# Attention in pairs: the softmax division moved from GpSimd into the product that turns the probabilities

## The chip, the core and the metric

The kernel is one program on one NeuronCore of a Trainium2 chip. Five engines work from queues of their own: TensorE (PE in the profile, with its weight loads as PEld), VectorE (DVE), ScalarE (ACT), GpSimd (POOL) and SyncE (SP, which issues most DMAs). They meet only at semaphores. The metric is the device time of one execution in microseconds.

## The reference, cut to what matters

Two transformer blocks run one after the other on 512 tokens of width 1024. Most of the time goes to weights and experts; the change touches three attentions. The first block mixes a dilated attention (three groups of four heads) with a latent attention whose keys are selected by an index score; the second has a latent attention of eight heads:

```python
s = jnp.where(valid[:, :, None, :], s, -jnp.inf)
p = jax.nn.softmax(s, axis=-1)
return jnp.einsum('bqhk,bqkr->bqhr', p.astype(c_kv.dtype), ckv_sel)
```

All is fp32: softmax over the keys, division by the row's sum included, then the product with the values.

## The kernel before

`stage_attention_pairs` is called three times, as the stages "dil" (dilated), "dsa" (latent with selection) and "mla" (latent of the second block). Each stage is a block of its own: its engines start together and the next stage starts after it. A stage has a list of items. An item is one head and one block of 128 queries, with `size[n]` keys: 16 items of 768 in dil; 32 items each in dsa and mla, 8 of 128, then 8 of 256, 8 of 384, 8 of 512. Items go in pairs p = (2p, 2p+1), and each engine has its work written out by hand:

- TensorE, for each p: the scores of pair p, the turn of item 2p-2, the values of pair p-2, the turn of item 2p-1. A *turn* transposes the probabilities in chunks of 128 keys (6 chunks for 768 keys, 1 to 4 in the others), so that keys lie on the partitions, as the product with the values needs them.
- VectorE: `dil_neg`, the scores with mask and row minimum of the negated value, for both items; between or behind them a copy of an even item's turned result from PSUM to `prob_t`; then the reciprocals of both sums into `inverse`; then work that stands beside the attention (`beside`): one round of the key selection per pair in dil and in the first pairs of dsa, the splitting of the retention's output in every fourth pair of mla.
- GpSimd: it multiplies the 128 x `size` probabilities of every item but the last two with `inverse`, in place (line 1757). VectorE does it for the last two (line 1748).
- ScalarE: `exp` with the row sums, the copy of an odd item's turned result, and the copy of the values' result.

There are four buffers for `prob` (n % 4), one bank for turned results in dil and two in dsa and mla. A turn waits for the scaling of its item (line 1693), and for the copy that empties its bank. The scores of pair p wait until the `neg` of pair p-1 are done. TensorE's queue runs in order, so scores that stand behind a waiting turn wait with it. The turn's line is 1698 and the `mm` of scores and values is line 183.

Of the kernel before, what the change touches and what calls it, by code (L numbers as in the profile page):

```python
# [18 lines left out]
F32 = mybir.dt.float32  # L19
# [3 lines left out]
ALU = mybir.AluOpType  # L23
# [3 lines left out]
P = 128  # L27
# [154 lines left out]
def mm(nc, out, lhsT, rhs, start, stop):  # L182
    return nc.tensor.matmul(out, lhsT, rhs, start=start, stop=stop, skip_group_check=True)  # L183
# [1458 lines left out]
def stage_attention_pairs(nc, b, tag, items, width, scale, bias_in=None, beside=None, values_in=None):  # L1642

    N = len(items)
    NP = N // 2
    with ExitStack() as own:
        neg = own.enter_context(nc.sbuf_tensor(f"{tag}_neg", [P, 2, width], F32))
        prob = own.enter_context(nc.sbuf_tensor(f"{tag}_prob", [P, 4, width], F32))
        prob_t = own.enter_context(nc.sbuf_tensor(f"{tag}_prob_t", [P, 4, width], F32))
        neg_max = own.enter_context(nc.sbuf_tensor(f"{tag}_neg_max", [P, N], F32))  # L1650
        total = own.enter_context(nc.sbuf_tensor(f"{tag}_total", [P, N], F32))
        inverse = own.enter_context(nc.sbuf_tensor(f"{tag}_inverse", [P, N], F32))
        scores_up = b.sem(f"{tag}_pair_scores_up")
        biased = b.sem(f"{tag}_biased")
        exp_done = b.sem(f"{tag}_exp_done")
        inverted = b.sem(f"{tag}_inverted")
        scaled = b.sem(f"{tag}_scaled")
        scaled_last = b.sem(f"{tag}_scaled_last")
        prob_up = b.sem(f"{tag}_prob_turned")
        prob_out = [b.sem(f"{tag}_prob_t_out_{by}") for by in ("vector", "scalar")]  # L1660
        values_up = b.sem(f"{tag}_pair_values_up")
# [2 lines left out]
        size = [bias.shape[-1] for _p, bias, _v, _d in items]  # L1664
# [3 lines left out]
        def turn_ps(n):  # L1668
            at = 2048 + 512 * (n % turn_bufs)
            return flat[:, at:at + size[n]]  # L1670

        def score_ps(n):
            return flat[:, (n % 2) * 1024:(n % 2) * 1024 + size[n]]

        def value_ps(n):
            at = DV * (n % 2)
            return b.ps[at:at + DV, 6 + n % 2, 0:P]

        with nc.Block() as block:
            @block.tensor  # L1680
            def _(pe):
                ident = b.const("identity")

                def scores(p):
                    if p >= 1:
                        pe.wait_ge(biased, 2 * p)
                    for one, two in zip(items[2 * p][0], items[2 * p + 1][0]):
                        for n, (col, cols, lhsT, rhs) in ((2 * p, one), (2 * p + 1, two)):
                            ins = mm(nc, score_ps(n)[:, col:col + cols], lhsT, rhs, True, True)
                    ins.then_inc(scores_up, 1)  # L1690

                def turn(n):
                    pe.wait_ge(*((scaled, n + 1) if n < N - 2 else (scaled_last, n - N + 3)))
                    if n >= turn_bufs:
                        last = n - turn_bufs
                        pe.wait_ge(prob_out[last % 2], last // 2 + 1)
                    for k in range(size[n] // P):
                        ins = nc.tensor.transpose(turn_ps(n)[:, k * P:(k + 1) * P], prob[:, n % 4, k * P:(k + 1) * P], ident)
                    ins.then_inc(prob_up, 1)

                def values(p):
                    if values_in and p == 0:
                        pe.wait_ge(*values_in)
                    pe.wait_ge(prob_out[0], p + 1)
                    pe.wait_ge(prob_out[1], p + 1)
                    if p >= 1:
                        pe.wait_ge(value_out, 2 * p)
                    for k in range(size[2 * p] // P):
                        for n in (2 * p, 2 * p + 1):
                            ins = mm(nc, value_ps(n), items[n][2][k], prob_t[:, n % 4, k * P:(k + 1) * P], k == 0,  # L1710
                                     k == size[n] // P - 1)
                    ins.then_inc(values_up, 1)

                for p in range(NP + 2):
                    if p < NP:
                        scores(p)
                    if 0 <= p - 1 < NP:
                        turn(2 * p - 2)
                    if p >= 2:
                        values(p - 2)  # L1720
                    if 0 <= p - 1 < NP:
                        turn(2 * p - 1)

            @block.vector
            def _(dve):
                if bias_in:
                    dve.wait_ge(bias_in, 16)
                for p in range(NP + 1):
                    for n in (2 * p, 2 * p + 1):
                        if p < NP:  # L1730
                            dve.wait_ge(scores_up, p + 1)
                            if n >= 2:
                                dve.wait_ge(exp_done, n - 1)
                            nc.vector.tensor_tensor_reduce(neg[:, n % 2, 0:size[n]], score_ps(n), items[n][1], -scale, 3e38,
                                                           ALU.add, ALU.min, neg_max[:, n:n + 1]).then_inc(biased, 1)
                        if p >= 1 and n == 2 * p + turn_bufs - 1:
                            turned = 2 * p - 2
                            dve.wait_ge(prob_up, turned + 1)
                            if p >= 3:
                                dve.wait_ge(values_up, p - 2)  # L1740
                            nc.vector.tensor_copy(prob_t[:, turned % 4, 0:size[turned]], turn_ps(turned)).then_inc(prob_out[0], 1)
                    for n in (2 * p, 2 * p + 1):
                        if p < NP:
                            dve.wait_ge(exp_done, n + 1)
                            nc.vector.reciprocal(inverse[:, n:n + 1], total[:, n:n + 1]).then_inc(inverted, 1)
                            if n >= N - 2:
                                dve.wait_ge(inverted, n + 1)
                                nc.vector.tensor_scalar(prob[:, n % 4, 0:size[n]], prob[:, n % 4, 0:size[n]], inverse[:, n:n + 1],
                                                        None, ALU.mult).then_inc(scaled_last, 1)
                    if beside and p < NP:  # L1750
                        beside(dve, p)

            @block.gpsimd
            def _(pool):
                for n in range(N - 2):
                    pool.wait_ge(inverted, n + 1)
                    nc.gpsimd.tensor_scalar(prob[:, n % 4, 0:size[n]], prob[:, n % 4, 0:size[n]], inverse[:, n:n + 1], None,
                                            ALU.mult).then_inc(scaled, 1)

            @block.scalar  # L1760
            def _(act):
# [1785 lines left out]
```

## Time and profile before

| what | value |
|---|---|
| median of 3 runs | 2942.19 us (2941.84 to 2947.71) |
| the profiled execution | 2944.48 us, its span 2942.7 us |
| TensorE busy | 2796.5 us (95%) |
| VectorE busy | 2006.3 us (68%) |
| ScalarE busy | 1079.8 us (37%) |
| GpSimd busy | 953.6 us (32%) |
| mean granted clock of TensorE | 0.975 |

A share of busy time is an average over many stages with different limits. What a change in the three attentions is worth has to be read inside them: which instruction starts late there, and what it waited for. In the rows below, a time in front is the start from the beginning of the span; brackets hold the idle time of the engine before that instruction and what ended it.

### The profile page before, as it was taken

To read this page: it belongs to the slowest core of one execution; us is meant where nothing else is said; L and a number is where in the kernel's file an instruction comes from. 1 tells how busy PE (TensorE), PEld (TensorE's weight loads), DVE (VectorE), ACT (ScalarE), POOL (GpSimd) and SP (SyncE) were. 2 spreads that over 40 slices of the span, in tenths; PEclk is the share of its full clock that TensorE was granted. 3 is DMA by queue.
4 is the path that set the end of the run, shared out by engine and by line. 5 is a ranking of instruction groups with operands and counts; after the bars stand their busy time and mean duration, and the time that the engine had idled before them with its cause. 6 is when DMAs were issued, how large, how long until landed. Compare 5 with 4: busy or idle time off the path is not lost. (4 is left out here: it accounts for less than half of the span.)

```text
span 2942.7 us, 37320 instructions
## 1 busy us (share of the span) xinstructions
PE 2796.5 (95%) x14083; PEld 2353.5 (80%) x14083; DVE 2006.3 (68%) x3480; ACT 1079.8 (37%) x1594; POOL 953.6 (32%) x612
## 2 busy tenths in 40 slices
PE   7999989978998999999989899999999999999998
PEld 6787878755787778878656789998899998998776
DVE  7864354767425873346354499898699888998877
ACT  3222233344424222233244335555333333333333
POOL 0000003242210000000022247667677777775220
PEclk9999999998999999999989899999999999999999
DMA  8964313110232963623011235666988888888994
GB/s 283 285 222 118 102 57 104 51 51 22 79 101 88 307 220 86 129 72 100 12 33 51 82 128 174 193 200 192 353 327 316 327 327 310 339 316 318 352 353 182
DMA packets 306536, 541.68 MB, mean 184 GB/s; under 512 B 19288, under 2 KB 199868, under 8 KB 288700
## 3 DMA queue, kind: packets, MB, share of 16 engines
q1 hardware_dynamic: 212704, 376.67, 37.9%
q0 software_dynamic: 36864, 134.23, 12.4%
q10 hardware_dynamic: 56796, 28.45, 3.4%
q8 instruction: 112, 1.84, 0.3%
q14 instruction: 60, 0.49, 0.1%
HBM read 498.90 MB, written 38.82 MB: 183 GB/s over the span
## 5 line engine op out<-in xcount | busy, mean ns | idle before, releaser
L183 PE MATMUL ps<-query_h_hi,expert_u_hi 128*128 128x384 f32 (+1 forms) x1152 | 400.1, 347 | 2.2 <-DVE query_h_lo L843 2.2
L183 PE MATMUL ps<-query_h_lo,expert_u_hi 128*128 128x384 f32 (+1 forms) x1152 | 396.2, 344 | 0.0
L2368 POOL TENSOR_TENSOR expert_u_lo<-feat,expert_u_hi 128x1024 fp32r<-128x1024 f32 x142 | 350.0, 2465 | 114.7 <-ACT expert_u_hi L2630 113.2
L183 PE MATMUL ps<-expert_v_hi,expert_w_hi 128*128 128x512 f32 x768 | 303.4, 395 | 8.8 <-DVE expert_w_lo L2536 6.5
L183 PE MATMUL ps<-expert_v_hi,expert_w_lo 128*128 128x512 f32 x768 | 301.1, 392 | 0.0
L183 PE MATMUL ps<-expert_v_lo,expert_w_hi 128*128 128x512 f32 x768 | 300.7, 392 | 0.0
L2541 DVE TENSOR_TENSOR expert_v_lo<-peer_s,expert_v_hi 128x1024 fp32r<-128x1024 f32 x128 | 204.4, 1597 | 121.5 <-ACT expert_v_hi L2638 120.4
L183 PE MATMUL ps<-ffn_h_hi,ffn_w_hi 128*128 128x512 f32 x704 | 279.2, 397 | 4.3 <-DVE ffn_h_lo L523 2.0
L183 PE MATMUL ps<-ffn_h_hi,ffn_w_lo 128*128 128x512 f32 x704 | 275.3, 391 | 0.0
L183 PE MATMUL ps<-ffn_h_lo,ffn_w_hi 128*128 128x512 f32 x704 | 275.2, 391 | 0.0
L246 DVE TENSOR_TENSOR ffn_w_lo<-ffn_w_raw,ffn_w_hi 128x2048 fp32r<-128x2048 f32 x64 | 146.5, 2289 | 158.8 <-ACT ffn_w_hi L230 158.8
L2652 ACT ACTIVATE tok<-ps 128x384 f32<-128x384 f32 x128 | 63.2, 494 | 471.1 <-PE ps L183 471.0
L183 PE MATMUL ps<-query_h_hi,expert_u_lo 128*128 128x384 f32 (+1 forms) x1152 | 231.8, 341 | 0.1
L183 PEld LDWEIGHTS ps<-query_h_hi,expert_u_hi 128*128 128x128 f32 x1152 | 218.0, 189 | 10.6 <-issue 2.4
L183 PEld LDWEIGHTS ps<-query_h_lo,expert_u_hi 128*128 128x128 f32 x1152 | 217.7, 189 | 7.9
L3162 POOL TENSOR_TENSOR in_w_lo<-in_w_raw,in_w_hi 128x2048 fp32r<-128x2048 f32 (+2 forms) x12 | 46.0, 3833 | 522.2 <-ACT in_w_hi L230 522.2
L183 PEld LDWEIGHTS ps<-query_h_hi,expert_u_lo 128*128 128x128 f32 x1152 | 203.7, 188 | 5.5 <-POOL expert_u_lo L2368 0.4
L1327 POOL COPY mla_k<-latents 128x256 f32<-128x256 f32 x4 | 1.4, 402 | 613.1 <-POOLq L1602 613.1
L230 ACT ACTIVATE ffn_w_hi<-ffn_w_raw 128x2048 fp32r<-128x2048 f32 x64 | 122.4, 1913 | 194.3 <-PE ps L183 156.2
L2638 ACT ACTIVATE expert_v_hi<-peer_s 128x1024 fp32r<-128x1024 f32 x128 | 135.0, 1055 | 146.8 <-PE ps L183 146.8
L183 PEld LDWEIGHTS ps<-expert_v_hi,expert_w_hi 128*128 128x128 f32 x768 | 144.5, 188 | 51.4 <-issue 23.4
L183 PEld LDWEIGHTS ps<-expert_v_hi,expert_w_lo 128*128 128x128 f32 x768 | 144.5, 188 | 31.3
(507 smaller groups left out, 6325.3 us busy)
## 6 DMA issues: line engine op xcount, KB each, us to landing
feat<-in_expert_u_blocks SPq DMA_DIRECT2D x64, 1024.0 KB, 6.5
peer_s<-in_expert_v_blocks SPq DMA_DIRECT2D x64, 1024.0 KB, 8.3
gate_rows<-expert_gates SPq DMA_DIRECT2D x31, 768.0 KB, 10.4
ffn_w_raw<-in_w_down SPq DMA_DIRECT2D x22, 1024.0 KB, 5.0
ffn_w_raw<-in_w_gate SPq DMA_DIRECT2D x43, 512.0 KB, 7.4
ffn_w_raw<-in_w_up SPq DMA_DIRECT2D x43, 512.0 KB, 8.6
gate_rows<-in_w_mod SPq DMA_DIRECT2D x21, 1024.0 KB, 7.2
gate_rows<-in_w_ada SPq DMA_DIRECT2D x18, 1024.0 KB, 6.5
```

The lines of the kernel that those rows point to most:

```text
L183: return nc.tensor.matmul(out, lhsT, rhs, start=start, stop=stop, skip_group_check=True)
L230: self.nc.scalar.activation(self.hi[:, j, 0:width], self.raw[:, j, 0:width], ACT.Copy).then_inc(self.hi_done, 1)
L246: self.nc.vector.tensor_tensor(self.lo[:, j, 0:width], self.raw[:, j, 0:width], self.hi[:, j, 0:width], ALU.subtract).then_inc(self.lo_don ...
L1327: nc.gpsimd.tensor_copy(dst, src)
L2368: nc.gpsimd.tensor_tensor(u_lo[:, n % 2, :, :], u_raw[:, n // 2 % 2, n % 2, :, :], u_hi[:, n % 2, :, :], ALU.subtract).then_inc(u_lo_done, 1)
L2541: nc.vector.tensor_tensor(v_lo[:, m % 2, :], v_raw[m // 2 % 2][:, m % 2, :], v_hi[:, m % 2, :], ALU.subtract).then_inc(v_lo_done, 1)
L2638: nc.scalar.activation(v_hi[:, m % 2, :], v_raw[m // 2 % 2][:, m % 2, :], ACT.Copy).then_inc(v_hi_done, 1)
L2652: nc.scalar.activation(slots[a % NS], b.ps[:, 6 + a % 2, 0:TD], ACT.Gelu).then_inc(gelu_done, 1)
L3162: nc.gpsimd.tensor_tensor(ws.lo[:, m % 2, 0:w], ws.raw[:, m % 2, 0:w], ws.hi[:, m % 2, 0:w], ALU.subtract).then_inc(ws.lo_done, 1)
```

## The change

The probabilities are no longer scaled in place. VectorE multiplies the 128 x 128 identity with an item's inverse sums, a value for each partition, and so writes a diagonal matrix into one of four buffers `diagonal[n % 4]`. The turn, until now a transposition with the identity, becomes an ordinary fp32 product with that diagonal matrix: `prob` stays the stationary operand, and what comes out is transposed and scaled in one go. GpSimd's block disappears, and VectorE's scaling of the last two items too. The turn waits for one semaphore, counted up by VectorE's multiplication.

```diff
                 def turn(n):
-                    pe.wait_ge(*((scaled, n + 1) if n < N - 2 else (scaled_last, n - N + 3)))
+                    pe.wait_ge(scaled, n + 1)
                     if n >= turn_bufs:
                         last = n - turn_bufs
                         pe.wait_ge(prob_out[last % 2], last // 2 + 1)
                     for k in range(size[n] // P):
-                        ins = nc.tensor.transpose(turn_ps(n)[:, k * P:(k + 1) * P], prob[:, n % 4, k * P:(k + 1) * P], ident)
+                        ins = mm(nc, turn_ps(n)[:, k * P:(k + 1) * P], prob[:, n % 4, k * P:(k + 1) * P], diagonal[:, n % 4, :],
+                                 True, True)
                     ins.then_inc(prob_up, 1)
...
                             nc.vector.reciprocal(inverse[:, n:n + 1], total[:, n:n + 1]).then_inc(inverted, 1)
-                            if n >= N - 2:
-                                dve.wait_ge(inverted, n + 1)
-                                nc.vector.tensor_scalar(prob[:, n % 4, 0:size[n]], prob[:, n % 4, 0:size[n]], inverse[:, n:n + 1],
-                                                        None, ALU.mult).then_inc(scaled_last, 1)
+                            dve.wait_ge(inverted, n + 1)
+                            if n >= 4:
+                                dve.wait_ge(prob_up, n - 3)
+                            nc.vector.tensor_scalar(diagonal[:, n % 4, :], b.const("identity"), inverse[:, n:n + 1],
+                                                    None, ALU.mult).then_inc(scaled, 1)
...
-            @block.gpsimd
-            def _(pool):
-                for n in range(N - 2):
-                    pool.wait_ge(inverted, n + 1)
-                    nc.gpsimd.tensor_scalar(prob[:, n % 4, 0:size[n]], prob[:, n % 4, 0:size[n]], inverse[:, n:n + 1], None,
-                                            ALU.mult).then_inc(scaled, 1)
```

On TensorE nothing changes its place. This is the queue before, in mla from the last turn of the 384-key items on (one row is a run of like instructions of the program; `mla_k_t` marks scores, `mla_prob_t` values):

```order
L1698 MATMUL ps<-consts,mla_prob 128x128 x4
L183 MATMUL ps<-mla_prob_t,mla_v 64x128 x6
L1698 MATMUL ps<-consts,mla_prob 128x128 x4
L183 MATMUL ps<-mla_k_t,mla_q_t 128x512 x2
L1698 MATMUL ps<-consts,mla_prob 128x128 x4
L183 MATMUL ps<-mla_prob_t,mla_v 64x128 x8
L1698 MATMUL ps<-consts,mla_prob 128x128 x4
```

The same place in the changed kernel:

```order
L183 MATMUL ps<-mla_diagonal,mla_prob 128x128 x4
L183 MATMUL ps<-mla_prob_t,mla_v 64x128 x6
L183 MATMUL ps<-mla_diagonal,mla_prob 128x128 x4
L183 MATMUL ps<-mla_k_t,mla_q_t 128x512 x2
L183 MATMUL ps<-mla_diagonal,mla_prob 128x128 x4
L183 MATMUL ps<-mla_prob_t,mla_v 64x128 x8
L183 MATMUL ps<-mla_diagonal,mla_prob 128x128 x4
```

The turn stands where it stood, with as many instructions in the program, and is now a product of line 183.

VectorE's queue before, in dil, through one pair (the rows `ISA` are the `neg` with its minimum, `MAX` and `MATCH_REPLACE` the selection round):

```order
L1734 ISA dil_neg,dil_neg_max<-ps,dil_bias 128x768
L1734 ISA dil_neg_max 128x1
L1741 COPY dil_prob_t<-ps 128x768
L1734 ISA dil_neg,dil_neg_max<-ps,dil_bias 128x768
L1734 ISA dil_neg_max 128x1
L1745 RECIPROCAL dil_inverse<-dil_total 128x1 x2
L1798 MAX idx_best<-tok 128x8
L1799 MATCH_REPLACE tok<-idx_best,tok 128x384
```

And in the changed kernel:

```order
L1733 ISA dil_neg,dil_neg_max<-ps,dil_bias 128x768
L1733 ISA dil_neg_max 128x1
L1740 COPY dil_prob_t<-ps 128x768
L1733 ISA dil_neg,dil_neg_max<-ps,dil_bias 128x768
L1733 ISA dil_neg_max 128x1
L1744 RECIPROCAL dil_inverse<-dil_total 128x1
L1748 TENSOR_SCALAR dil_diagonal<-consts,dil_inverse 128x128
L1744 RECIPROCAL dil_inverse<-dil_total 128x1
L1748 TENSOR_SCALAR dil_diagonal<-consts,dil_inverse 128x128
L1791 MAX idx_best<-tok 128x8
L1792 MATCH_REPLACE tok<-idx_best,tok 128x384
```

Behind each reciprocal stands one multiplication of 128 x 128, so two for each pair, ahead of the selection and of the next pair's `neg`.

## Rows read from the trace of the kernel before

**Rows 1.** Windows, the three stages: start:end, length, busy (count) by engine, clock, DMA

```profile
600.20:649.60 49.40, 37.40 (x384) 27.93 (x384) 34.07 (x82) 29.38 (x57) 30.71 (x14) 1.00 0.00 1
697.90:757.40 59.50, 51.35 (x304) 31.58 (x304) 37.82 (x139) 33.52 (x113) 31.23 (x30) 0.85 0.00 1
1516.20:1569.70 53.50, 48.01 (x304) 30.68 (x304) 30.63 (x122) 34.67 (x114) 32.55 (x30) 0.87 0.00 1
```

**Rows 2.** Groups by line, dil: shapes, count, busy us, mean ns, idle before, releaser

```profile
L1757 POOL TENSOR_SCALAR dil_prob<-dil_prob,dil_inverse 128x768 f32<-128x768 f32 x14 | 30.7, 2205 | 37.3 <-DVE dil_inverse L1745 37.3
...
L1698 PE MATMUL ps<-consts,dil_prob 128*128 128x128 f32 x96 | 14.0, 282 | 7.3 <-POOL dil_prob L1757 5.7 <-DVE dil_prob L1748 1.6
L183 PE MATMUL ps<-dil_prob_t,dil_v 128*64 128x128 f32 x192 | 12.2, 277 | 1.7 <-ACT tok L1779 1.7
```

**Rows 3.** Timeline, dil, one pair: start us, us, engine, line, instruction, count, idle

```profile
614.68 4.39 POOL L1757 TENSOR_SCALAR dil_prob<-dil_prob,dil_inverse 128x768 f32<-128x768 f32 x2 [0.78 <-DVE dil_inverse L1745]
614.84 1.57 PE L183 MATMUL ps<-dil_qk_t 64*128 64x512 f32 x12
...
615.60 0.17 DVE L1745 RECIPROCAL dil_inverse<-dil_total 128x1 f32<-128x1 f32 x1 [1.02 <-ACT dil_prob L1768]
...
616.94 0.88 PE L1698 MATMUL ps<-consts,dil_prob 128*128 128x128 f32 x6 [0.53 <-POOL dil_prob L1757]
...
617.75 1.53 PE L183 MATMUL ps<-dil_prob_t,dil_v 128*64 128x128 f32 x24
...
620.01 1.57 PE L183 MATMUL ps<-dil_qk_t 64*128 64x512 f32 x12
```

**Rows 4.** Timeline, mla, the scores of one pair at 256, 384 and 512 keys

```profile
1533.12 1.03 PE L183 MATMUL ps<-mla_k_t,mla_q_t 96*128 96x256 f32 x4
...
1544.62 1.46 PE L183 MATMUL ps<-mla_k_t,mla_q_t 96*128 96x384 f32 x4
...
1559.13 1.88 PE L183 MATMUL ps<-mla_k_t,mla_q_t 96*128 96x512 f32 x4
```

**Rows 5.** Timeline, mla, 512 keys: values, the two turns, the next values

```profile
1557.61 1.09 PE L183 MATMUL ps<-mla_prob_t,mla_v 128*64 128x128 f32 x16
...
1558.64 0.66 PE L1698 MATMUL ps<-consts,mla_prob 128*128 128x128 f32 x4
...
1560.97 0.42 PEld L1698 LDWEIGHTS ps<-consts,mla_prob 128*128 128x128 f32 x4 [0.79 <-POOL mla_prob L1757]
...
1561.56 1.09 PE L183 MATMUL ps<-mla_prob_t,mla_v 128*64 128x128 f32 x16
```

**Rows 6.** Timeline, dsa, VectorE between a pair's exponentials and its selection round

```profile
711.50 0.16 DVE L1745 RECIPROCAL dsa_inverse<-dsa_total 128x1 f32<-128x1 f32 x1 [0.33 <-ACT dsa_prob L1768]
711.58 0.67 DVE L1798 MAX8 idx_best<-tok 128x8 f32<-128x512 f32 x1
```

**Rows 7.** VectorE's scaling of the last items: groups (dsa), timeline (dil)

```profile
L1748 DVE TENSOR_SCALAR dsa_prob<-dsa_prob,dsa_inverse 128x512 f32<-128x512 f32 x2 | 1.0, 486 | 0.1
...
640.28 0.16 DVE L1745 RECIPROCAL dil_inverse<-dil_total 128x1 f32<-128x1 f32 x1
...
640.48 0.62 DVE L1748 TENSOR_SCALAR dil_prob<-dil_prob,dil_inverse 128x768 f32<-128x768 f32 x1
```

**Rows 8.** Windows with TensorE at its lower clock, in dsa and mla

```profile
702.40:715.90 13.50, 13.05 (x45) 8.01 (x45) 11.49 (x45) 7.18 (x31) 6.83 (x10) 0.50 0.01 2
...
726.30:729.50 3.20, 3.20 (x16) 2.23 (x15) 1.39 (x7) 2.00 (x7) 2.81 (x3) 0.50 0.00 0
...
1518.20:1531.70 13.50, 12.70 (x48) 8.65 (x49) 7.06 (x38) 8.16 (x35) 8.59 (x12) 0.50 0.01 2
```

**Rows 9.** Ahead of dil, TensorE with transpositions alone: timeline, and two windows

```profile
591.21 8.01 PE L1616 MATMUL ps<-consts,dil_qk 128*128 128x128 f32 x48 [6.19 <-PEq L2955]
...
594.00:596.00 2.00, 2.00 (x11) 2.00 (x11) 0.69 (x1) 0.86 (x2) 0.00 (x0) 0.50 0.97 301
...
598.00:600.00 2.00, 1.22 (x12) 0.98 (x9) 1.58 (x3) 1.14 (x2) 0.00 (x0) 1.00 0.54 92
```

More of the change, by code:

```diff
@@ L1652, in stage_attention_pairs @@
         inverse = own.enter_context(nc.sbuf_tensor(f"{tag}_inverse", [P, N], F32))
+        diagonal = own.enter_context(nc.sbuf_tensor(f"{tag}_diagonal", [P, 4, P], F32))
         scores_up = b.sem(f"{tag}_pair_scores_up")
@@ L1657, in stage_attention_pairs @@
         scaled = b.sem(f"{tag}_scaled")
-        scaled_last = b.sem(f"{tag}_scaled_last")
         prob_up = b.sem(f"{tag}_prob_turned")
@@ L1681, in _ @@
             def _(pe):
-                ident = b.const("identity")
                 def scores(p):
```

## The prediction

> **What bounds the kernel now.** I first cut the span into windows for the three attentions, because only they are touched: 49.4 us in dil, 59.5 in dsa, 53.5 in mla, 162.4 of 2942.7 us together [rows 1]. They follow one another and other stages, each as a block of its own, so what a stage gains or loses goes into the end time in full. No engine is busy throughout in any of them, so inside each one asks who waits for whom.
>
> In dil the groups by line name GpSimd: 14 scalings of 2.2 us, and TensorE's turns stood idle 5.7 us for them [rows 2]. The timeline of one pair shows it from near [rows 3]. Scores start at 614.84 and again at 620.01, a period of 5.17 us. In it TensorE waits 0.53 us for GpSimd ahead of the first turn; otherwise scores, turn, values and turn follow one another. So TensorE has only 0.53 us of air in 5.17, and that is the number on which everything hangs: GpSimd is late by little, and TensorE is nearly full itself. VectorE has 1.02 us of air in the same period, ahead of the second reciprocal.
>
> In mla at 512 keys the period is 3.95 us, from values at 1557.61 to values at 1561.56 [rows 5]. The weights of the turn waited 0.79 us for GpSimd, but the scores in front of them, begun at 1559.13 with 1.88 us [rows 4], end at 1561.01, and the turn starts at 1560.98. GpSimd comes just in time there and costs 0 to 0.13 us. The bound is TensorE. In the first eight pairs of dsa it is VectorE with its selection rounds: between a pair's reciprocals it idles 0.33 us, and the round starts 0.08 us behind the second [rows 6].
>
> **The change part by part.**
>
> *The turn as a product.* The counts say how many passes TensorE makes. A transposition is one: 96 for 16 items of 6 chunks; an fp32 product is two: 192 for the 96 products with the values [rows 2]. The length of a product's pass comes from the scores, two products in four passes: 1.03, 1.46 and 1.88 us at 256, 384 and 512 columns [rows 4]. Another 128 columns cost 0.43 or 0.42 us, so 0.107 us per pass of 128, and four passes of 128 about 0.60. Six transpositions take 0.88 us and four 0.66 [rows 3, 5], so 0.11 each. A chunk thus needs 0.214 us in place of 0.11. A turn of six becomes twelve passes, 0.60 + 8 x 0.107 = 1.46, plus 0.58 us against before. That holds where the first weights are loaded ahead; the gaps between groups in dil (values behind the turn's start after 0.81 us, though 6 x 0.11 is 0.66) say that they aren't, so up to 0.70. I take 0.65. By the same count a turn of four gains 0.37 to 0.48, one of three 0.27 to 0.37.
>
> The Trainium skill ("TensorE: Matmul & The Clock Gate", Terms) calls the transposing mode four times faster for FP32. By that a chunk would go from 0.11 to 0.44 us, and the 256 chunks of the three stages would cost an estimated 84 us less the waits; the count and the spacing above show a factor of two, and I go by them.
>
> *GpSimd's scaling goes.* It takes its waits along: 0.53 us a period in dil, 0 to 0.13 at 512 keys. At 384 keys, by the nearest row (512 keys, with the weights waiting but TensorE hardly), 0.1 to 0.5; I take 0.3. Nothing else waits for GpSimd there.
>
> *VectorE's multiplication.* The trace has none of 128 x 128 with a column of scalars. Above it lies 0.486 us at 512 columns, below it a reciprocal of one column with 0.16 [rows 6, 7]; a line through 0.486 and 0.62 at 768 gives 0.28. It starts 0.20 us after its reciprocal (640.28, 640.48), since it waits for that result, and the next instruction starts about 0.08 before its end, as behind the reciprocal in [rows 6]. So reciprocal and multiplication hold VectorE for 0.40 us in place of 0.08: plus 0.32 an item. The first item's falls into the idle time of 0.33 or 1.02 us; the second's is in the way of the selection and the next `neg`. The added wait for the turn four items back is over by then, because the item's `exp` has waited for the same turn. In dil the rest is hidden: VectorE's air is 1.02 us and the period gets longer. In dsa's eight pairs with selection VectorE is the bound: 8 x 0.32 = 2.6, I take 2.3, since the first pair has other waits. What is hidden costs up to 0.3 us a pair if TensorE is not the bound after all.
>
> *Sum for dil.* Period 5.17 - 0.53 + 2 x 0.65 = 5.94, plus 0.8 (0.6 to 0.9). There are 5 such periods, from the scores of pair 2 to those of pair 7: 4.0. Ahead, the first pair's turns come earlier, without GpSimd's 2.2 us, but the longer turn and VectorE's copy give that back: plus 0.5. Behind, four turns gain 2.6 and lose GpSimd's 0.53 and the 1.6 us that the last turns waited for VectorE [rows 2], but there is one bank for turned results, and the turn of item 14 must now wait for ScalarE's copy of item 13, which I put at 1.0: plus 1.5. Together 6.0 (5.0 to 6.7).
>
> *Sum for the 384 and 512 keys of dsa and mla.* At 512: 0.37 + 0.48 less 0.1, plus 0.75 a pair; at 384: 0.27 + 0.37 less 0.3, plus 0.3. Four pairs each: 4.2 in each stage (3.6 to 4.8).
>
> *The early pairs and the clock.* TensorE runs at the lower of its two levels (0.50 of 2.4 GHz) for 13.5 us in dsa and in mla and once more for 3.2 us in dsa [rows 8]. In mla it is busy 12.70 of those 13.50 us. If the clock rises when it did, the 14 or so chunks there cost 14 x 0.21 = 3 us less about 2 of waiting, plus 1.1. If it never falls, each chunk is back at 0.107 and the stage wins 1.6. A product works TensorE harder than a transposition, so I expect it up some us earlier: minus 0.1 in mla. In dsa VectorE covers the first stretch, and the second, at 726, came after a pause in which turns waited for GpSimd; without it some 2 us come back: 2.3 - 2.0, plus 0.3.
>
> All: 6.0 + (4.2 + 0.3) + (4.2 - 0.1) = 14.6 us. On the profiled span this gives 2957.3; the profiled execution (2944.48) lies 2.3 us above the median, and on the median 2942.19 it gives **2956.8 us**.
>
> **The rivals.**
>
> *The turn hides (not slower).* If a product chunk grew by less than 0.53/12 = 0.044 us, half of the measured 0.11, the turn would fit into the time that TensorE waits for GpSimd, and only the wins stay: in dil VectorE's 0.32 less the waits, plus 1.5, and about 0.2 us in each of 16 long pairs, minus 3.2. That gives 2940.5, within 0.2%. For it speaks only that weights are loaded beside the work; the counts speak against it. 6%.
>
> *The clock is up throughout.* Products in place of transpositions would keep it at the higher level: mla 4.2 - 1.6, and with dil's 6.0 and dsa's 4.5 it is 2955.3. What speaks for transpositions keeping it down is little: 48 of them alone, from 591.21 on, took the clock from 0.50 to 1.00 [rows 9]. The Trainium skill has a rule to this end ("TensorE: Matmul & The Clock Gate", Part 4): a transposition doesn't count as busy for the clock the way a product does; this row disagrees. 14%.
>
> *The clock stays down as long as before:* plus 2.0 in dsa and 1.2 in mla, 2960.0. 13%.
>
> *VectorE is the bound* since the multiplication costs the 0.49 of 512 columns: 0.2 us more for each of 16 items in dsa, 2960.0. 4%.
>
> *A product's chunk costs the fourfold of a transposition's:* 0.22 more for each of 256 chunks, 3013. 2%.
>
> **How the numbers follow.** The forecast gets 61%. Low ends of all three sums with the clock up (5.0 + 3.6 + 3.6 - 1.6 + 0.3, some 11) give 2953, high ends with the clock down (6.7 + 4.8 + 4.8 + 2.3 + 1.1, some 20) 2962; with 2 to 3 us for runs that scatter by some us and for clocks of later stages the range is 2950 to 2963. It holds the forecast, both clocks and VectorE for most of their part; the hidden turn and the fourfold stay outside. 0.2% of the time is 5.9 us, about what a measurement can tell from no change. Slower by more: 88%. Within: the hidden turn, 6%, and 3% of the forecast's lower tail, 9%. Faster: 3%, a hidden turn with better clocks.
>
> **What would show it.** Right: 192 turn passes in dil and 160 each in dsa and mla; a period of about 5.9 us in dil with TensorE never idle ahead of a turn; 4.7 us at 512 keys; multiplications of 0.2 to 0.3 us on VectorE; GpSimd without work in the three. Wrong: turns that still wait, now for VectorE; a turn of six under 1.1 us; dil at 5.2 us a pair; or a clock that falls in dil, where it was 1.00 throughout.

## The result, and the profile after

The changed kernel takes 2964.6 us (median; 2961.8 to 2965.65) beside 2943.3 for the kernel before on the same chip: 1.0069 times, 95% interval 1.0056 to 1.0083. Over all runs of the two kernels the medians are 2964.45 us (13 runs) and 2943.93 us (57 runs), a distance of 20.5 us. The forecast was 2956.8 us with a range up to 2963: the sign was right, the size too small.

The profiled execution of the changed kernel took 2965.65 us, its span 2963.9. Windows over the three stages of the kernel after, as in [rows 1] (start:end, length, busy time and count of PE, PEld, DVE, ACT, POOL, granted clock, DMA share, GB/s):

```profile
600.40:653.70 53.30, 46.99 (x468) 39.35 (x468) 37.60 (x96) 27.47 (x55) 0.00 (x0) 1.00 0.01 1
704.00:767.40 63.40, 58.33 (x380) 43.91 (x380) 45.62 (x169) 32.39 (x111) 0.00 (x0) 0.87 0.00 1
1529.00:1587.00 58.00, 55.50 (x380) 42.53 (x380) 38.28 (x152) 33.03 (x112) 0.00 (x0) 0.88 0.00 1
```

GpSimd has no work left in any of them, and TensorE has 468 instructions instead of 384 in dil and 380 instead of 304 in each of the others (the windows cut off a few of the first scores). The turns alone are 192 in dil, from the view of one tile (duration in ns: least, median, most), and 160 in each of the others:

```profile
L183 PE MATMUL ps<-dil_diagonal,dil_prob x192: 275/275/377, 603.9 to 650.1; 128*128 128x128 f32 x192
```

Measured tightly, from a stage's first `neg` on VectorE to the end of its last product with values, and with the steps from one pair's values to the next pair's behind it:

| stage | before, us | after, us | more | forecast |
|---|---|---|---|---|
| dil | 46.72 | 53.16 | 6.44 | 6.0 |
| dsa | 57.28 | 63.36 | 6.08 | 4.5 |
| mla | 51.62 | 57.95 | 6.33 | 4.1 |
| of mla: last eight steps (384 and 512 keys) | 26.86 | 31.45 | 4.59 | 4.2 |
| of mla: first seven steps (128 and 256 keys) | 19.63 | 21.38 | 1.75 | -0.1 |
| all three | 155.62 | 174.47 | 18.85 | 14.6 |

One pair in dil, TensorE's timeline in the kernel after (start, length, engine, line, instruction, count; an idle time would stand in brackets), to be held against [rows 3]:

```profile
616.12 1.60 PE L183 MATMUL ps<-dil_diagonal,dil_prob 128*128 128x128 f32 x12
617.66 1.53 PE L183 MATMUL ps<-dil_prob_t,dil_v 128*64 128x128 f32 x24
619.12 1.60 PE L183 MATMUL ps<-dil_diagonal,dil_prob 128*128 128x128 f32 x12
620.65 1.57 PE L183 MATMUL ps<-dil_qk_t 64*128 64x512 f32 x12
```

A turn is now 12 passes and 1.60 us where it was 6 and 0.88, and nothing is idle between the four. The pair takes 6.03 us in place of 5.17. At 512 keys in mla, the kernel after, against [rows 5]:

```profile
1573.30 1.06 PE L183 MATMUL ps<-mla_diagonal,mla_prob 128*128 128x128 f32 x8
1574.29 1.09 PE L183 MATMUL ps<-mla_prob_t,mla_v 128*64 128x128 f32 x16
1575.31 1.16 PE L183 MATMUL ps<-mla_diagonal,mla_prob 128*128 128x128 f32 x8
1576.31 1.88 PE L183 MATMUL ps<-mla_k_t,mla_q_t 96*128 96x512 f32 x4
1578.03 1.05 PE L183 MATMUL ps<-mla_diagonal,mla_prob 128*128 128x128 f32 x8
1579.01 1.09 PE L183 MATMUL ps<-mla_prob_t,mla_v 128*64 128x128 f32 x16
```

From values to values it is 4.72 us, 3.95 before. A turn of four is 1.06 us, 0.66 before. And VectorE's diagonal, from the view of its tile in the kernel after:

```profile
L1748 DVE TENSOR_SCALAR dil_diagonal<-consts,dil_inverse x16: 285/286/289, 602.7 to 645.0; 128x128 f32<-128x128 f32 x16
```

The two stretches at the lower clock, as in [rows 8], and what follows each in its stage, in the kernel after:

```profile
1530.20:1543.80 13.60, 13.27 (x54) 10.29 (x53) 9.51 (x49) 7.23 (x32) 0.00 (x0) 0.50 0.00 0
1543.80:1587.00 43.20, 41.56 (x324) 31.73 (x324) 28.13 (x100) 24.61 (x78) 0.00 (x0) 1.00 0.01 2
707.60:724.60 17.00, 16.56 (x60) 12.57 (x60) 15.30 (x61) 7.73 (x34) 0.00 (x0) 0.50 0.00 1
724.60:767.40 42.80, 40.18 (x313) 30.22 (x312) 27.21 (x96) 23.66 (x74) 0.00 (x0) 1.00 0.00 1
```

In mla the clock is down for as long as before (13.65 us). In dsa there is one stretch of 17.1 us where there were two, of 13.65 and 3.4: the second is gone, and the first is longer by as much.

### The profile page after: what moved, and what is told of

The parts are those of the page before. It is cut to its first block and busy times, and to the rows that moved or that the text cites. A ratio compares the mean times of both kernels' runs of the same rounds, so it can differ in the third digit from the quotient of the medians.

```text
span 2963.9 us, 37898 instructions
## 1 busy us (share of the span) xinstructions
PE 2819.8 (95%) x14339; PEld 2387.7 (81%) x14339; DVE 2026.1 (68%) x3554; ACT 1079.2 (36%) x1594; POOL 859.6 (29%) x538
## 5 line engine op out<-in xcount | busy, mean ns | idle before, releaser
L2623 ACT ACTIVATE expert_u_hi<-feat 128x1024 fp32r<-128x1024 f32 x142 | 149.5, 1053 | 55.7 <-DMA feat<-in_expert_u_blocks 53.5
```

The costliest lines, as they stand in the source:

```text
L2623: nc.scalar.activation(u_hi[:, n % 2, :, :].rearrange("p k c -> p (k c)"), u_raw[:, n // 2 % 2, n % 2, :, :].rearrange("p k c -> p (k c)") ...
```

## The experiments

**The second pass or the place of the scaling.** The change puts a second pass into the turn and moves the scaling from GpSimd to VectorE. The theory was the forecast's: the pass costs, the move gains a little. The rival: VectorE's multiplication and its waits cost a good part. Three kernels take one of the two each.

The first goes back to the transposition and leaves the diagonal unused, so that the probabilities stay unscaled:

```diff
-                        ins = mm(nc, turn_ps(n)[:, k * P:(k + 1) * P], prob[:, n % 4, k * P:(k + 1) * P], diagonal[:, n % 4, :],
-                                 True, True)
+                        ins = nc.tensor.transpose(turn_ps(n)[:, k * P:(k + 1) * P], prob[:, n % 4, k * P:(k + 1) * P], b.const("identity"))
```

> The changed kernel, with the turn made as a transposition with the identity again; the diagonal is still computed by VectorE and waited for, but not used, so the probabilities stay unscaled. Theory (the second pass of the turn on TensorE is what costs, GpSimd's absence is a small gain): dil falls below the kernel before, to a period of 4.7 to 4.9 us (5.17 before, 6.03 after) and a stage of 44 to 45 us (46.7 before, 53.2 after); mla about 50 (51.6, 58.0); dsa 56 to 59 (57.3, 63.4); the whole 2937 to 2943 us. Rival (VectorE's multiplication and its chain of waits cost a good part): dil stays over 5.2 us a pair, the whole at 2950 us or more.

The second is the kernel before with only the product:

```diff
-                        ins = nc.tensor.transpose(turn_ps(n)[:, k * P:(k + 1) * P], prob[:, n % 4, k * P:(k + 1) * P], ident)
+                        ins = mm(nc, turn_ps(n)[:, k * P:(k + 1) * P], prob[:, n % 4, k * P:(k + 1) * P], ident, True, True)
```

> The kernel before, with GpSimd's scaling kept and only the turn made as an fp32 product with the identity. Theory (second pass is the cost, and it also covers GpSimd's lateness): a pair in dil takes 5.9 to 6.1 us, as in the changed kernel, with no wait for GpSimd left ahead of the turn; mla as the changed kernel within 1 us; dsa 2 to 3 us shorter than there, since VectorE multiplies no diagonal beside the selection; the whole 2959 to 2964 us. Rival (GpSimd's waits stay and add to the longer turn): 6.4 us a pair in dil, some 3 us more in the stage than the changed kernel, the whole 2966 to 2972 us.

The third takes VectorE's multiplication out of the changed kernel, so that nothing scales the probabilities:

```diff
-                        ins = mm(nc, turn_ps(n)[:, k * P:(k + 1) * P], prob[:, n % 4, k * P:(k + 1) * P], diagonal[:, n % 4, :],
+                        ins = mm(nc, turn_ps(n)[:, k * P:(k + 1) * P], prob[:, n % 4, k * P:(k + 1) * P], b.const("identity"),
...
-                            nc.vector.reciprocal(inverse[:, n:n + 1], total[:, n:n + 1]).then_inc(inverted, 1)
-                            dve.wait_ge(inverted, n + 1)
-                            if n >= 4:
-                                dve.wait_ge(prob_up, n - 3)
-                            nc.vector.tensor_scalar(diagonal[:, n % 4, :], b.const("identity"), inverse[:, n:n + 1],
-                                                    None, ALU.mult).then_inc(scaled, 1)
+                            nc.vector.reciprocal(inverse[:, n:n + 1], total[:, n:n + 1]).then_inc(scaled, 1)
```

> The changed kernel without VectorE's multiplication: the turn is a product with the identity that waits for the reciprocal, so the probabilities stay unscaled and nothing but the second pass and GpSimd's absence differs from the kernel before. Theory: dil as in the changed kernel (6.0 us a pair, 53 us), mla shorter by 0 to 1 us, dsa by 2 to 3 us (eight pairs with selection, 0.3 us each); the whole 2960 to 2963 us. Rival (the multiplication is on the path everywhere): each of the three stages 4 to 5 us shorter, the whole near 2951 us.

Measured (medians; behind them the ratio of the means to the kernel before, with its interval):

| | GpSimd scales | VectorE makes the diagonal | nobody scales |
|---|---|---|---|
| one pass | 2943.93 us | 2946.0 us, 1.0004 (0.9995 to 1.0013) | |
| two passes | 2964.75 us, 1.0071 (1.0057 to 1.0085) | 2964.45 us, 1.0069 (1.0056 to 1.0083) | 2963.6 us, 1.0067 (1.0053 to 1.0081) |

The second pass costs 20.8 us under GpSimd's scaling and 18.5 under VectorE's: it is the whole of the loss. The move is worth nothing that can be measured in the total, in either row. With one pass that nothing is made of opposite parts: dil took 50.18 us (46.72 before; for 6.8 us of it TensorE stood at the lower clock, which it does in dil in neither kernel), mla 49.99 (51.62) and dsa 57.04 (57.28). In the product kernel with GpSimd a pair of dil took the same 6.03 us:

```profile
616.90 1.57 PE L183 MATMUL ps<-dil_qk_t 64*128 64x512 f32 x12
618.40 1.60 PE L183 MATMUL ps<-consts,dil_prob 128*128 128x128 f32 x12
...
622.93 0.70 PE L183 MATMUL ps<-dil_qk_t 64*128 64x512 f32 x2
```

There dil took 54.03 us, mla 58.5 and dsa 61.2: GpSimd's 4.4 us of scaling a pair lie wholly behind the longer turns in these pairs, as the theory had it. Without the multiplication dsa fell to 61.0 us (1.9 to 2.4 less than in the first two profiles of the changed kernel), while dil went from 53.16 to 52.83 only. Mla took 53.71 us there, 4.2 less than in the first profile of the changed kernel; but TensorE stood at the lower clock for 3.41 us only, and the changed attention with the same 3.41 us takes 54.59 or 54.13 us (two profiles shown further down). So the multiplication is worth 0.4 to 0.9 us there.

All three totals lie above what was expected, by 3.0, 0.8 and 0.6 us. The theory missed clearly in one place: with one pass and no GpSimd, dil was to fall to 4.7 to 4.9 us a pair and came to 5.45, as the rival had it, though the rival's total of 2950 us or more did not come. VectorE's timeline in that kernel, from one second reciprocal round to the next:

```profile
624.19 0.16 DVE L1743 RECIPROCAL dil_inverse<-dil_total 128x1 f32<-128x1 f32 x1
624.39 0.29 DVE L1747 TENSOR_SCALAR dil_diagonal<-consts,dil_inverse 128x128 f32<-128x128 f32 x1
625.37 0.16 DVE L1743 RECIPROCAL dil_inverse<-dil_total 128x1 f32<-128x1 f32 x1 [0.70 <-ACT dil_prob L1760]
625.57 0.29 DVE L1747 TENSOR_SCALAR dil_diagonal<-consts,dil_inverse 128x128 f32<-128x128 f32 x1
625.77 0.56 DVE L1790 MAX8 idx_best<-tok 128x8 f32<-128x384 f32 x1
626.36 0.09 DVE L1791 MATCH_VALUE_LOAD tok<-idx_best,tok 128x8 f32 x1
626.44 0.54 DVE L1791 MATCH_REPLACE8 tok<-idx_best,tok 128x384 f32<-128x384 f32 x1
627.02 0.96 DVE L1732 CUSTOM_DVE_ANT_0 dil_neg<-ps,dil_bias 128x768 f32<-128x768 f32 x1
627.90 0.08 DVE L1732 DVE_READ_ACCUMULATOR2_ANT dil_neg_max<- 128x1 f32 x1
627.90 0.95 DVE L1739 COPY dil_prob_t<-ps 128x768 f32<-128x768 f32 x1
628.77 0.95 DVE L1732 CUSTOM_DVE_ANT_0 dil_neg<-ps,dil_bias 128x768 f32<-128x768 f32 x1
```

One instruction stands at the end of the other; the only gap is 0.70 us, for the `exp` of the `neg` that VectorE itself has just finished. So that gap is a part of VectorE's own round and no spare time. The same round in the kernel before has a gap of 1.02 us and no multiplications, and is just as tight:

```profile
615.60 0.17 DVE L1745 RECIPROCAL dil_inverse<-dil_total 128x1 f32<-128x1 f32 x1 [1.02 <-ACT dil_prob L1768]
...
616.34 0.55 DVE L1799 MATCH_REPLACE8 tok<-idx_best,tok 128x384 f32<-128x384 f32 x1
616.92 0.96 DVE L1734 CUSTOM_DVE_ANT_0 dil_neg<-ps,dil_bias 128x768 f32<-128x768 f32 x1
...
617.85 0.96 DVE L1741 COPY dil_prob_t<-ps 128x768 f32<-128x768 f32 x1
618.73 0.95 DVE L1734 CUSTOM_DVE_ANT_0 dil_neg<-ps,dil_bias 128x768 f32<-128x768 f32 x1
...
620.78 0.16 DVE L1745 RECIPROCAL dil_inverse<-dil_total 128x1 f32<-128x1 f32 x1 [1.02 <-ACT dil_prob L1768]
```

TensorE's 0.53 us for GpSimd ran beside it.

**GpSimd relieved.** To see that from the other side, GpSimd was given less to do in the kernel before: in dil ScalarE scales the last 256 columns of every first item. The kernel also has the idle products described further down.

```diff
+        shared = lambda n: width > 512 and n % 2 == 0 and n < N - 2
...
                     pe.wait_ge(*((scaled, n + 1) if n < N - 2 else (scaled_last, n - N + 3)))
+                    if shared(n):
+                        pe.wait_ge(scaled_act, n // 2 + 1)
...
+                    if p < NP and shared(2 * p):
+                        n = 2 * p
+                        act.wait_ge(inverted, n + 1)
+                        nc.scalar.activation(prob[:, n % 4, 512:size[n]], prob[:, n % 4, 512:size[n]], ACT.Copy,
+                                             scale=inverse[:, n:n + 1]).then_inc(scaled_act, 1)
```

> The kernel before with its GpSimd scaling, the idle products of the filled kernel, and in dil the last 256 columns of every first item scaled by ScalarE, so that GpSimd has 512 columns there. Theory (TensorE waits 0.53 us a pair for GpSimd and for nothing else): the pair in dil falls to 4.7 to 4.9 us, dil to 44 to 45 us, mla at 48.3 us as with the idle products, the whole 2937 to 2941 us. Rival (ScalarE's longer chain or VectorE, which set 5.45 us in the run with the single pass, take over): 5.1 us or more a pair, the whole 2941 to 2945 us.

Measured: 2942.13 us, 0.9994 (0.9985 to 1.0003), so no better than before within what can be told; mla 48.26 us as expected, but dil 46.20 and 5.11 to 5.25 us a pair. The rival held. TensorE in that kernel:

```profile
617.17 1.57 PE L183 MATMUL ps<-dil_qk_t 64*128 64x512 f32 x12
619.38 0.84 PE L1706 MATMUL ps<-consts,dil_prob 128*128 128x128 f32 x6 [0.64 <-ACT dil_prob_t L1792]
```

The turn waits as long as ever, now for ScalarE's copy that empties the one bank of turned results. That copy stands behind ScalarE's own scaling of 0.49 us, which the edit put there, so this run doesn't show what TensorE alone would make of GpSimd's time. What it does show is VectorE: its round is full there, too, and the only gap is the 1.02 us for the `exp`.

**The stages apart.** In one kernel dil alone has the change, in the other dsa and mla alone (the function stands in the program twice, as before and as after, and each stage calls one):

```diff
-    stage_attention_pairs(nc, b, tag, items, S, DQ ** -0.5, beside=beside)
+    stage_attention_scaled(nc, b, tag, items, S, DQ ** -0.5, beside=beside)
```

> The change in dil alone; dsa and mla as in the kernel before. Theory (the three stages add up, and nothing outside them belongs to the change): dil 53.2 us against 46.7, the whole 6.4 us over the kernel before, 2948 to 2953 us. Rival (some 2 us more arise outside the stages, behind them): 2953 to 2956 us already here.

> The change in dsa and mla alone; dil as in the kernel before. Theory, from the profiles that have the same low-clock stretches on both sides: dsa plus 7 us, mla plus 5.6 to 6.3, the whole 12.6 to 13.5 us over the kernel before, 2955 to 2959 us; with the change in dil alone the two differences add up to 18 to 21 us. The forecast's own terms (4.5 and 4.1, a clock that comes back sooner): plus 8.6, near 2952.5 us.

Measured: dil alone 2951.25 us, 1.0021 (1.0012 to 1.0030), which is 7.3 us more than the 2943.98 us of the kernel before beside them; the other two 2960.55 us, 1.0054 (1.0040 to 1.0068), 16.6 us more. In the traces dil (53.16 and 46.70 us) and dsa (57.17 and 63.35) are those of the kernels they come from. Mla took 51.36 us in the first, as before, and 54.13 in the second, where the lower clock lasted 3.41 us:

```profile
1525.00:1528.40 3.40, 3.40 (x16) 2.96 (x18) 2.71 (x16) 1.80 (x10) 0.00 (x0) 0.50 0.00 0
1528.40:1578.40 50.00, 47.78 (x366) 36.40 (x366) 34.92 (x133) 30.51 (x101) 0.00 (x0) 1.00 0.01 1
```

The first total is as the theory had it. The second lies 1.5 us above the theory's end, and 8 us above the forecast's own terms, which are out as a forecast of the total: their 8.6 us are below the interval (11.8 to 20.0 us). Yet in the profiled execution of that kernel the three stages together are just 8.6 us longer than in the first profile of before; the rest of the program took 2794.8 us there against 2787.1, and why it did is open. The two totals add up to 23.9 us where the whole change makes 20.5; the intervals (2.6 and 4.1 us to either side) allow that.

**Further profiles.** A term of the forecast rests on when the clock rises, and that was read from one execution. So both kernels were profiled again.

> The changed kernel once more, for a second profile. Theory (the 2.3 us that the first profile shows outside the three attentions, most of it behind mla, are the scatter of where the clock falls): the three stages repeat to within 0.5 us each (53.2, 63.4, 58.0), while the stretch behind mla moves by 1 us or more, with other low-clock stretches in it. Rival (they belong to the change): the stretch behind mla repeats to within 0.5 us at the same low-clock stretches.

> The kernel before once more, for a second profile. Two profiles of the changed kernel differ in mla by 3.4 us (57.95, 54.59) with 13.65 and 3.41 us at the lower clock. Theory (the low-clock stretch at the head of a stage is a scatter between executions, not a property of the schedule): this profile, too, differs from the first of before in one of dsa, mla or the stretches outside by 1 us or more, where the low-clock stretches differ, while dil and the pairs at 384 and 512 keys repeat to 0.1 us. Rival (it belongs to the schedule): 13.65 us at the lower clock in mla again and 51.6 us.

> The kernel before for a third profile, for the scatter of the stages and of the rest. Theory (the low clock at 726 us in the first profile was chance): no low-clock stretch between 720 and 735 us, dsa near 55.8 us as in the second profile. Rival (a property of the schedule that the second profile missed): there again, dsa near 57.3 us.

> A further profile of the changed kernel, for how its executions scatter. Theory (the clock comes back sooner in mla in most executions, but not in all): 3.41 us at the lower clock and mla at 54 to 55 us; the rest outside the three attentions anywhere from 2786 to 2795 us. Rival (13.65 us is its usual state): mla at 58 us.

> As the run before it: mla at 54 to 55 us with 3.41 us at the lower clock (theory), or 58 us with 13.65 (rival). If the rest stays over 2789 us in all four, the change costs some 3 us outside the attentions, too; if it falls to 2786 to 2788 in some, that is scatter.

> As the two runs before it: mla 54 to 55 us (theory) or 58 us (rival); rest over 2789 us (belongs to the change) or also below (scatter).

> As the three runs before it: mla 54 to 55 us (theory) or 58 us (rival); rest over 2789 us (belongs to the change) or also below (scatter).

| profile | dil | dsa (at the lower clock) | mla (at the lower clock) | all the rest |
|---|---|---|---|---|
| before, first | 46.72 | 57.28 (17.1) | 51.62 (13.65) | 2787.1 |
| before, second | 46.70 | 55.77 (13.65) | 51.62 (13.65) | 2791.4 |
| before, third | 46.71 | 57.25 (17.1) | 51.67 (13.65) | 2785.5 |
| after, first | 53.16 | 63.36 (17.1) | 57.95 (13.65) | 2789.4 |
| after, second | 53.16 | 62.94 (13.65) | 54.59 (3.41) | 2793.3 |
| after, third to sixth | 53.15 to 53.16 | 63.35 to 63.36 (17.1) | 57.83 to 57.89 (13.65) | 2792.4, 2786.7, 2789.3, 2786.8 |

Pairs whose clock is the same repeat to 0.1 us. The first of these expectations, that the stages repeat to 0.5 us, held in dil and dsa and failed in mla, by 3.36 us; the stretch behind mla moved by 1.5 us, as expected. The two lines show mla in that second profile, with its 3.4 us at the lower clock:

```profile
1535.70:1539.10 3.40, 3.40 (x16) 2.82 (x16) 2.91 (x19) 1.92 (x9) 0.00 (x0) 0.50 0.00 0
1539.10:1588.40 49.30, 47.06 (x362) 35.93 (x360) 34.08 (x127) 29.67 (x97) 0.00 (x0) 1.00 0.01 1
```

Of the second profile of before both halves came true: dsa differs by 1.5 us from the first, and mla repeats. The theory that the low stretches at a stage's head are mere chance holds for single profiles (55.77 us in dsa, 54.59 in mla) and fell as a rule: the changed kernel has 13.65 us in mla in five profiles of six, and the kernel before in all three. So in each of the last four runs the rival held, mla near 58 us. The other kernels add to that. With fp32 products as turns in mla and no idle products there are three more profiles: 13.65 us once (GpSimd scales) and 3.41 twice (nobody scales; the change in dsa and mla alone), so 3.41 in three of nine. With transpositions it is 13.65 us in all five. The stretch at 726 us was there in two of three profiles of before, the third among them against the theory, and in none of after; with the change in dil alone, where dsa is as before, it was there again. The clock in 720 to 735 us, second profile of before:

```profile
720.00:735.00 15.00, 13.57 (x82) 7.86 (x83) 9.27 (x35) 10.32 (x35) 10.84 (x10) 1.00 0.00 1
```

and third profile of before:

```profile
720.00:735.00 15.00, 13.65 (x79) 8.25 (x79) 8.36 (x32) 9.04 (x29) 9.94 (x10) 0.89 0.00 1
```

What does scatter is the rest, 2785.5 to 2791.4 us before and 2786.7 to 2793.3 after. Its means differ by 1.7 us, less than either spread; the profiles don't make it a part of the change. And what mla wins by an earlier clock doesn't show in the whole: the execution with 54.59 us in mla took 2965.74 us, more than the median.

**Idle products that hold the clock up.** Both kernels were given idle products where TensorE waits ahead of the stage and behind the first two scores:

```diff
                 ins.then_inc(turned, 1)
+            if len(jobs) == 16:
+                pe.wait_ge(out_act, 5)
+                for _ in range(4):
+                    mm(nc, b.ps[:, 0, 0:P], ident, ident, True, True)
...
                     if p < NP:
                         scores(p)
+                    if p < 2 and width == S:
+                        for _ in range(2):
+                            mm(nc, b.ps[:, 7, 256:384], b.const("identity"), b.const("identity"), True, True)
```

> The kernel before, with idle products on TensorE in places where it waits: four of identity by identity behind the transpositions ahead of dsa and of mla, two behind each of the first two scores. Theory (the low clock of the early pairs follows the thin work around the stage's start): the low-clock stretch in mla falls from 13.65 to 0 to 3.4 us and mla to 48 to 50 us (51.6 before), dsa loses 0 to 2; the whole 2937 to 2942 us. Rival (such filling doesn't reach the clock, and costs its own time): stretches as before, the whole 2944 to 2947 us.

> The changed kernel with the same idle products. Theory: with the clock up in the early pairs mla is near 54 us (57.95 and 54.59 in the two profiles), dsa 62 to 63; the whole 2958 to 2962 us, so that the distance to the kernel before with the same products stays 19 to 21 us: the clock is not where the missing microseconds of the forecast are. Rival (the low clock of the early pairs is what the changed kernel loses more by): the distance falls to 15 or 16 us.

Measured: 2943.91 us for the kernel before with them, 0.9997 (0.9988 to 1.0006), and 2964.9 us for the changed kernel, 1.0069 (1.0055 to 1.0083). Both totals miss the theory, by 1.9 and 2.9 us. The windows over mla, kernel before with idle products:

```profile
1516.50:1531.50 15.00, 12.35 (x79) 8.52 (x80) 9.46 (x52) 11.23 (x43) 9.32 (x13) 1.00 0.00 1
1516.50:1567.00 50.50, 44.23 (x312) 28.01 (x312) 31.02 (x124) 34.30 (x113) 32.50 (x30) 1.00 0.00 1
```

and the changed kernel with them:

```profile
1529.50:1544.50 15.00, 13.41 (x91) 10.58 (x92) 12.01 (x63) 10.78 (x41) 0.00 (x0) 1.00 0.00 1
1529.50:1586.00 56.50, 52.13 (x392) 39.86 (x392) 38.32 (x154) 34.53 (x114) 0.00 (x0) 1.00 0.00 1
```

The clock is up throughout mla in both. The stage falls to 48.27 us (3.35 less) and to 53.88 us, so the change costs 5.6 us there at the upper clock and 6.3 at the lower: the first seven steps differ by 1.07 us at the upper and by 1.75 at the lower, the last eight by 4.59 in both. The distance between the kernels stays at 21.0 us, as the theory had it. In dsa the same products did less: 10.24 us at the lower clock were left in both kernels, and the stage took 55.77 and 62.92 us, as in the second profiles. Of the 3.35 us that mla of the kernel before wins, its total shows nothing (the interval is 3.5 us less to 1.8 more). Over all profiles but that of the next experiment, the rest takes 2792.0 us on average in the six that have 3.41 us or nothing at the lower clock in mla, and 2788.2 in the eleven that have 13.65. The two groups overlap (2786.2 to 2795.3 us and 2783.3 to 2792.4) and hold different kernels, so whether the program gives back elsewhere what mla wins stays open.

**One pass of another type.** The last kernel holds the probabilities and the diagonal as fp32r:

```diff
-        prob = own.enter_context(nc.sbuf_tensor(f"{tag}_prob", [P, 4, width], F32))
+        prob = own.enter_context(nc.sbuf_tensor(f"{tag}_prob", [P, 4, width], F32R))
...
-        diagonal = own.enter_context(nc.sbuf_tensor(f"{tag}_diagonal", [P, 4, P], F32))
+        diagonal = own.enter_context(nc.sbuf_tensor(f"{tag}_diagonal", [P, 4, P], F32R))
```

> The changed kernel with the probabilities and the diagonal held as fp32r, so that the turn is one product of that type in place of an fp32 product; the rounding of that type is then in the result. Theory (the number of passes is the cost): the turn goes back to about 0.9 us for six chunks, dil to about 5.4 us a pair as with the transposition beside VectorE's multiplication, the whole 2944 to 2948 us. Rival (a product with 128 moving columns of this type takes as long as the two passes): dil at 6.0 us, the whole near 2964 us.

Measured: 2993.89 us, 1.0171 (1.0153 to 1.0189), far beyond both. In dil the theory holds: a turn of six takes 0.85 us, and the steps in the steady pairs are 5.44 or 5.45 us like those of the run with the transposition:

```profile
627.22 0.85 PE L183 MATMUL ps<-dil_diagonal,dil_prob 128*128 128x128 f32 x6 [0.41 <-ACT dil_prob_t L1768]
```

But dsa took 74.5 us and mla 76.7. Windows in mla, dsa and dil of that kernel:

```profile
1540.00:1615.00 75.00, 73.12 (x296) 51.24 (x296) 37.61 (x147) 31.59 (x107) 0.00 (x0) 0.50 0.00 1
703.90:765.20 61.30, 58.09 (x210) 39.09 (x208) 38.94 (x146) 25.66 (x91) 0.00 (x0) 0.50 0.00 1
608.30:615.00 6.70, 6.70 (x45) 5.53 (x43) 5.34 (x15) 3.00 (x7) 0.00 (x0) 0.50 0.01 2
```

TensorE is busy 73.12 of 75 us in mla and stays at the lower clock for all of them. The edit also changes the type that ScalarE's `exp` and VectorE's multiplication write, but in dil these took 0.94 and 0.29 us as ever. The run with the transposition has the same queue with as many passes, and there the clock rose after 13.6 us of the stage:

```profile
1519.90:1533.50 13.60, 13.45 (x51) 8.85 (x51) 10.20 (x51) 8.36 (x36) 0.00 (x0) 0.50 0.00 1
1533.60:1568.00 34.40, 31.87 (x236) 20.67 (x236) 27.37 (x97) 23.70 (x73) 0.00 (x0) 1.00 0.01 2
```

## Why the prediction was right in sign and too small

- **What it got right.** The second pass is the loss, as the table of the first experiments shows. The counts (192 turn passes in dil, 160 each in dsa and mla), the multiplication (0.286 us, 0.28 forecast), the step at 512 keys (4.72, forecast 4.7), a clock of 1.00 in dil and TensorE never idle ahead of a turn in the steady pairs came as said. The multiplication is worth 1.94 us in dsa (62.94 us with it and 61.00 without it, both with 13.65 us at the lower clock; 2.3 forecast).
- **Sizes.** The turn of six grew by 0.72 us (0.65 taken, 0.70 the upper bound), so the pair in dil is 6.03 and not 5.94 us, and the stage is longer by 6.44 and not 6.0. The last eight steps cost 4.6 and not 4.2 us in mla, and as much in dsa (31.44 against 26.85 us in the second profiles, which have the upper clock there). Together that is 1.2 us of what was missing.
- **The step that failed: "The early pairs and the clock".** It had the clock up "some us earlier" in mla, since a product works TensorE harder than a transposition, and put minus 0.1 us there. In five profiles of six the clock rose when it did before, and the early pairs cost 1.75 us more. In the one where it rose sooner (3.41 us) the stage took 54.59 us, 2.97 more than before and less than the forecast's 4.1; the mechanism is there, but it isn't the usual case. In dsa the step took 2.0 us for the second stretch at the lower clock. That stretch did go, but it had cost 1.5 us only (57.28 us in the first profile of before, 55.77 in the second, which has no such stretch), and the first stretch is longer by 3.4 us, which costs 0.42 (63.36 against 62.94). Besides, the step put the longer turns of the early pairs in dsa at nothing, since VectorE was to cover them. Where both kernels have 13.65 us at the lower clock, dsa is 7.17 us longer: 4.6 in the last eight steps, 1.94 for the multiplication, and 0.63 that are there without the multiplication, too (61.00 us), and so come with the longer turns. With the two terms of the clock (minus 1.51, plus 0.42) that is plus 6.08 and not 4.5. The early parts of mla and dsa make some 3 us of the 4.25 that were missing in the stages. What the rows showed is nearest to the forecast's own rival, "the clock stays down as long as before", with 2960.0 us.
- **The base.** The sum was put on a median of 2942.19 us of three runs; over 57 runs it is 2943.93. That is 1.7 us. The stages' 18.85 us on it give 2962.8, inside the range; the last 1.7 us up to 2964.45 are no larger than the scatter of the rest, and stay open.
- **A step that was wrong and cost nothing:** TensorE's 0.53 us for GpSimd as the bound in dil, and VectorE's 1.02 us of air. VectorE's round was as long as the pair, its wait being for a result of its own work. Because the longer turns made TensorE the bound at 6.03 us, the sum for dil came out all the same.
- **The chances.** They don't add up: the forecast's 61% less its lower tail of 3%, with the four slower rivals, makes 91% for slower, not 88, and the hidden turn's 6% is counted with 9.

The rival that the clock is up throughout got 14% and held in no profile without idle products. It went with the Trainium skill's rule ("TensorE: Matmul & The Clock Gate", Part 4) that a transposition doesn't count for the clock as a product does. These runs don't support that rule: fp32 products in the turn's place left the lower clock in mla as it was in six profiles of nine, and fp32r products made it far longer than transpositions did. That it was shorter in three of nine, and in none of five with transpositions, can be chance.

## What to carry to other kernels

Give a transposition more work only where TensorE has room for it: at 512 keys the second pass cost nearly its full length (0.77 us a pair, for two turns longer by 0.40 each), in dil about its length less the 0.53 us that TensorE had waited, and what it freed on GpSimd had been waiting beside another engine's round. An engine's gap is spare time only if what ends it doesn't depend on that same engine's last instruction. And a gain that hangs on when the clock rises needs more than one profile before it goes into a sum, and a look at whether the whole gets shorter with it.

## What the runs showed of the hardware

- Nearly the same work can stand at either level of the clock. With the turn as an fp32r product TensorE was busy 73.12 of 75 us in mla and its granted clock 0.50 all the time; with transpositions in the same places it rose to 1.00 after 13.6 us, and with twice the passes in fp32 after 13.65 us in six profiles of nine and after 3.41 in three. Why an fp32r product does this, no run shows.
- 13.65 us at the lower clock at the head of mla go away with eight idle products of 128 columns ahead of the first turn (1.00 in both filled kernels), and 3.35 us of the stage of the kernel before with them; in dsa 10.24 us were left, and the total got no shorter (2943.91 us).
- An fp32r product of 128 columns took as long as a transposition: 0.85 us for six chunks, where the fp32 product took 1.60.
